# Weight tiles laid out in memory as they lie on chip, in a kernel of two transformer blocks

## The chip, the cores and the metric

The kernel runs on one core of a Trainium2 chip. The metric is the time of one execution on the device in microseconds; the time before is the median of three executions. A profile was taken of one more execution.

## What is computed

Everything is float32. Two blocks follow each other on a sequence of 256 tokens of width 1024, the first with 256 context tokens beside them.

```python
def first_block(x, c, ctx, c_ctx, w_mod, b_mod, ...):
    for layer in range(2):
        mod_l = silu(c) @ w_mod[layer] + b_mod[layer]      # six rows of 1024: shift, scale, gate, twice
        mod_c = silu(c_ctx) @ w_mod[layer] + b_mod[layer]
        ...
        y_lat, y_ctx = _mixer_ab(...) if layer == 0 else _mixer_c(...)
        x = _layernorm(ALPHA * x + g1 * y_lat, ...)
        f_lat = _peer(x * (1 + sc2) + sh2, peer_wq[layer], peer_keys[layer], peer_u[layer], peer_v[layer])
        x = _layernorm(ALPHA * x + g2 * f_lat, ...)
        ...                                                # the same for the context in layer 0
def second_block(x, w_in, ...):
    proj = rms_norm(x) @ w_in                              # gMLP, LRU and SSD branches, and gates
    merged = sum(gate_i * (branch_i(proj) @ w_branch_i))
    x = x + merged @ w_out
    x = x + relu(rms_norm(x) @ w_mlp_up) ** 2 @ w_mlp_down
    return rms_norm(x)
```

`_peer` picks for each token and each of 8 heads the 16 best of 16384 experts, takes their rows of `peer_u` for a dot product with the token, and adds their rows of `peer_v` weighted by the result.

## The kernel before, in words

The program is a chain of stages, each closed by a barrier of all engines (`stage`, L54 to L61). A stage writes one program for each engine, and the engines meet through semaphores.

All large weights go through one class, `Weights` (L77 to L125). It holds `weight_slots`, two slots of [128, 8, 512] numbers, 16 KB in each of 128 partitions and 2 MB together. `weight_plan` (L2152) lists every product in the order of execution as (name, matrix, columns, blocks of rows). `tiles` (L89) cuts an entry into tiles of 1024 rows by 512 columns; the tile's row number k*128+p goes to partition p, piece k. So one tile is read as 8 pieces of 512 numbers, 2 KB, for each partition, and the pieces of a partition lie 128 rows of the matrix apart. There are 92 tiles, one of which (the last of `ab_qkv`) has 256 columns. `load` (L106) issues one DMA on SP's queue for one tile; its semaphore is `loaded[slot]`.

`stage_linear` (L128) multiplies. SP loads tile i+2 when the matmuls of tile i are done (`mm_done`, L239 to L248), so a load has the matmuls of tile i+1 to come in. The plan runs on over the borders of stages, so the first two tiles of the next product are on their way when a stage ends. Where a product has four or more tiles of full width, one block of rows and no side work, the engines run a hardware loop over pairs of tiles, and SP's address is worked out from the loop's register (L241 to L244). That is `b_mlp1` with 8 tiles, for example. `stage_linear` can also carry side work (`side`), lists of small programs for each engine that are put between the matmul groups; SP issues the loads of the side work first (L233 to L235), before any weight load of that stage, but behind those issued in the stage before. Such side work is the LRU convolution (`conv_parts`, L1734, in `b_lg`), the LRU itself (`lru_parts`, L1770, in `b_za`), the gMLP (`gmlp_parts`, L1686, in `b_xbc`), the SSD convolution (`conv_parts` in `b_z`), the SSD (`ssd_parts`, L1856, in `b_g`) and the gates (`gate_parts`, L2037, in `b_wc`). `conv_parts` loads four rows of taps and one of biases, one number to a piece (L1744, L1745), and VectorE waits for all five.

`Modulation` (L384 to L462) forms the rows of `c @ w_mod`: each tile is multiplied by two columns only, 8 matmuls of 128x512, VectorE adds the bias, and SP stores the two rows to memory (L454). The order of SP for tile i (L448 to L456) is: wait for the matmuls, load tile i+2, wait for VectorE, store the rows of tile i, load the bias of tile i+2. At its end SP waits until all stores have landed (L458; in the first stage L497 comes after it). It runs in four stages: alone in `mod0` with 4 tiles (L484; SP also loads the constants and x there, ahead of tile 3), and spread over the work of `mlstm` (8 tiles), `attn` (4) and `gla` (8, L1419).

```python
            self.weights.load(sp, i + 2)

            sp.wait_ge(self.taken, i + 1)
            at = self.first + i * BANK
            sp.dma_start(self.mod_rows[:, at:at + BANK], self.rows[:, i % 2, :]).then_inc(self.stored[i % 2], 16)
            bias(i + 2)
```

The expert stages (`stage_peer`, L1127) use the two weight slots as a ring of 8 rows for the gathers of `peer_u` (L1182), and a ring of their own for `peer_v` (L1187); each of the 1536 gathers, issued by GpSimd, takes 128 rows of 4 KB. No weight tile is in flight then: the plan has a `None` there, and `begin` (L115) starts it anew in the layer norm behind.

Of the kernel before, what the change touches and what calls it, by code (L numbers as in the profile page):

```python
# [9 lines left out]
F32 = mybir.dt.float32  # L10
# [4 lines left out]
P = 128  # L15
D = 1024
KC = D // P
# [4 lines left out]
BANK = 512  # L22
# [8 lines left out]
def ds(start, size):  # L31
    return bass.ds(start, size)


class Stage:


    def __init__(self, nc, name, ctx):
        self.nc, self.name, self.ctx, self.sems = nc, name, ctx, []
# [6 lines left out]
    def sb(self, name, shape, dt=F32):  # L46
        return self.ctx.enter_context(self.nc.sbuf_tensor(f"{self.name}_{name}", shape, dt))
# [28 lines left out]
class Weights:  # L76
# [11 lines left out]

    def tiles(self, entry):  # L89

        _, w, n_cols, kb = entry
        rows = w.rearrange("(b k p) n -> b p k n", p=P, k=KC)
        return [(rows[b], n0, min(BANK, n_cols - n0)) for n0 in range(0, n_cols, BANK) for b in range(kb)]

    def ahead(self, i):

# [6 lines left out]
            at += 1  # L103
        return None

    def load(self, sp, i, n0=None):  # L106

        tile = self.ahead(i)
        if tile is None:
            return  # L110
        rows, first, width = tile
        slot = (self.n + i) % 2
        sp.dma_start(self.slots[:, slot, :, 0:width], rows[:, :, ds(first if n0 is None else n0, width)]).then_inc(self.loaded[slot], 16)

    def begin(self, sp):  # L115

# [11 lines left out]
def stage_linear(nc, name, weights, act_t, tiles, out, feature=False, func=None, side=None, rows=None):  # L128
# [2 lines left out]

    planned, w, n_cols, kb = weights.plan[weights.at]
    assert planned == name, (planned, name)
    n_tok = tiles[-1][0] + tiles[-1][1]
    full, tail = divmod(n_cols, BANK)
# [11 lines left out]
    def groups(width):  # L149

        if feature:
            return [(f, P, n_tok, f // per_bank, f % per_bank * n_tok) for f in range(width // P)]
        return [(m, size, width, m, 0) for m, (_, size) in enumerate(tiles)]
# [7 lines left out]
    with stage(nc, name) as st:  # L161
# [5 lines left out]
        parts = side(st) if side else []  # L167

        def do(engine, eng, at):
            if at < len(parts) and engine in parts[at]:  # L170
                parts[at][engine](eng)
# [49 lines left out]
        def run(eng, one):  # L221

            if pairs:
                with eng.Fori(0, pairs) as i:
                    for s in range(2):
                        one(i * 2 + s, i * (2 * BANK) + s * BANK, BANK, s, i)
            for t in rest:
                one(t, t * BANK, tail if t == full else BANK, t % 2, t // 2)

        with nc.Block() as block:  # L230
            @block.sync
            def _(sp):
                for part in parts:  # L233
                    if "sync" in part:
                        part["sync"](sp)  # L235
                if rows:
                    rows.load(sp, rows_loaded)
                looped = max(pairs - 1, 0)
                if looped:  # L239
                    with sp.Fori(0, looped) as i:  # L240
                        for s in range(2):  # L241

                            sp.wait_ge(mm_done, i * 2 + (s + 3))
                            weights.load(sp, s + 2, i * (2 * BANK) + (s + 2) * BANK)  # L244
                for i in range(2 * looped, steps):

                    sp.wait_ge(mm_done, i + 3)
                    weights.load(sp, i + 2)  # L248
                if rows:

                    sp.wait_ge(rows_loaded, 16 * len(rows.pairs))
                    rows.there = True

            @block.tensor
            def _(pe):
                pe.sem_inc(mm_done, 2)

                def one(t, n0, width, half, turn):
                    for b in range(kb):
                        i = t * kb + b  # L260
                        multiply(pe, i, width, i // 2 if isinstance(i, int) else turn, half, b, t)
                run(pe, one)
                for at in range(steps * len(groups(BANK)), len(parts)):
                    do("tensor", pe, at)

            @block.scalar
            def _(act):
                act.sem_inc(act_out, 2)  # L268

                def one(t, n0, width, half, turn):  # L270
                    per = kb * len(groups(BANK))
                    if side:
                        for at in range(t * per, (t + 1) * per):
                            do("scalar", act, at)
                    empty(act, act_out, t * kb + kb, n0, width, half, False, t)
                run(act, one)
                for at in range(steps * len(groups(BANK)), len(parts)):
                    do("scalar", act, at)

            @block.vector  # L280
            def _(dve):
                dve.sem_inc(dve_out, 2)  # L282
                if both:
                    run(dve, lambda t, n0, width, half, turn: empty(dve, dve_out, t * kb + kb, n0, width, half, True, t))
                for at in range(len(parts)):
                    do("vector", dve, at)
# [96 lines left out]
class Modulation:  # L383
# [3 lines left out]


    def __init__(self, nc, st, weights, name, silu_c, bias, mod_rows, first, banks):
        planned, _, n, _ = weights.plan[weights.at]  # L390
        assert planned == name, (planned, name)
        self.nc, self.weights, self.silu_c, self.banks = nc, weights, silu_c, banks
        self.tiles = n // BANK
        self.bias, self.mod_rows, self.first = bias, mod_rows, first
        self.bias_sb = st.sb("mod_bias", [2, 2, BANK])
        self.rows = st.sb("mod_rows", [2, 2, BANK])
        self.used, self.taken = st.sem("mod_used"), st.sem("mod_taken")
        self.bias_loaded = [st.sem(f"mod_bias_loaded{s}") for s in range(2)]
        self.stored = [st.sem(f"mod_stored{s}") for s in range(2)]
        self.link_sem = st.sem("mod_chain")  # L400
        self.links = 0
# [1750 lines left out]
def weight_plan(a):  # L2152


    plan = []

    def some(w, *parts):
        for name, at, n in parts:
            plan.append((name, w[:, at:at + n], n, 1))

    some(a["w_mod"][0], ("mod0_first", 0, 2 * D))
    qkv = 4 * M_W + 16
    some(a["ab_w_in"][0], ("ab_v", 2 * M_W, M_W), ("ab_qk", 0, 2 * M_W), ("ab_o", 3 * M_W, M_W), ("ab_qkv", qkv, A_Q + 2 * A_KV))
    some(a["w_mod"][0], ("mod0_rest", 2 * D, 4 * D))
    some(a["w_mod"][1], ("mod1_first", 0, 2 * D))
    some(a["ab_w_out"][0], ("ab_out", 0, D))
    some(a["peer_wq"][0], ("l0_peer_q", 0, HALVES * P))
    plan.append(None)
    ck, cv = H_C * P, H_C * DV_C
    some(a["gla_w_in"][0], ("c_q", 0, ck), ("c_k", ck, ck), ("c_v", 2 * ck, cv), ("c_g", 2 * ck + cv, cv))  # L2170
    some(a["w_mod"][1], ("mod1_rest", 2 * D, 4 * D))
    some(a["gla_w_out"][0], ("c_out", 0, D))
    some(a["peer_wq"][1], ("l1_peer_q", 0, HALVES * P))
    plan.append(None)
    za, xb, lg, z, xbc, dt, g = 0, 2 * D, 3 * D, 4 * D, 5 * D, 7 * D, 7 * D + S_HEADS
    some(a["w_in_2"][0], ("b_xb", xb, D), ("b_lg", lg, D), ("b_za", za, 2 * D))
    some(a["w_branch_b_2"][0], ("b_wb", 0, D))
    some(a["w_in_2"][0], ("b_xbc", xbc, 2 * D), ("b_z", z, D), ("b_g", g, 3 * D))
    some(a["w_branch_a_2"][0], ("b_wa", 0, D))
    some(a["w_branch_c_2"][0], ("b_wc", 0, D))  # L2180
    some(a["w_out_2"][0], ("b_out", 0, D))
    some(a["w_mlp_up_2"][0], ("b_mlp1", 0, 4 * D))
    plan.append(("b_mlp2", a["w_mlp_down_2"][0], D, 4))
    return plan
# [174 lines left out]
    }  # L2359


def build(nc, a, const_d, out):
    mod_rows = nc.dram_tensor("mod_rows", [DEPTH, 2, 6 * D], F32, kind="Internal").ap()

    def row(layer, context, chunk):
# [11 lines left out]
    with ExitStack() as ctx:  # L2377
        sb = buffers(nc, ctx)
        consts = {k: sb(f"const_{k}", list(v.shape)) for k, v in const_d.items()}
        x = sb("x_tiles", [P, TT, D])  # L2380
        weights = Weights(nc, ctx, weight_plan(a))
        landed = [ctx.enter_context(nc.semaphore(f"row_landed{k}")) for k in range(TOPK)]
        silu_c = sb("silu_c", [P, KC, 2])
        stage_conditions(nc, weights, a["c"], a["c_ctx"], silu_c)
# [4 lines left out]
        with ExitStack() as c1:  # L2389
# [14 lines left out]
            with ExitStack() as c2:  # L2404
                keys_t = buffers(nc, c2)("l0_keys_t", [P, HALVES + 4, P])
                with ExitStack() as c3:
                    sb = buffers(nc, c3)
                    keys = sb("l0_keys", [P, HALVES, P])
                    rows = NormRows(sb, "l0_ln1", [((0, 1), row(0, True, 2)), ((2, 3), row(0, False, 2))], ln(0, 0), mods(0, 3))
# [3 lines left out]
            with ExitStack() as c2:  # L2413

                rows = NormRows(buffers(nc, c2), "l0_ln2", [((0, 1), row(0, True, 5)), ((2, 3), row(0, False, 5))], ln(0, 1), mods(1, 0))
                stage_residual_norm(nc, "l0_ln2", x, y, both, rows, weights=weights, turn=(ident, h, h_t))
            mixer_c(nc, weights, consts, a, h, h_t, y, mod_args[1])
            with ExitStack() as c2:
                keys_t = buffers(nc, c2)("l1_keys_t", [P, HALVES + 4, P])
                with ExitStack() as c3:  # L2420
                    sb = buffers(nc, c3)
                    keys = sb("l1_keys", [P, HALVES, P])
                    rows = NormRows(sb, "l1_ln1", [((2, 3), row(1, False, 2))], ln(1, 0), [((2, 3), row(1, False, 4), row(1, False, 3))])
# [3 lines left out]
            with ExitStack() as c2:  # L2427
                rows = NormRows(buffers(nc, c2), "l1_ln2", [((2, 3), row(1, False, 5))], ln(1, 1))
# [20 lines left out]
```

## Time and profile before

| | |
|---|---|
| median of 3 executions | 4336.35 us (4330.54 to 4346.75) |
| the profiled execution | 4338.26 us |
| its span, first to last instruction | 4336.4 us |
| mean granted clock of TensorE | 0.893 |
| TensorE matmuls busy | 3253.2 us |
| VectorE busy | 1875.8 us |
| GpSimd busy | 1439.1 us |
| read from memory | 1025.19 MB, 237 GB/s over the span |

The table gives averages over stages with different limits. What a transfer is worth is read where an engine waits for it, so the rows below are those of the queues, of the waits that name a transfer, and of the few places where a weight tile or a load behind it is waited for.

### The profile page before, as it was taken

What the parts mean: (1) busy time and instruction counts of PE and PEld (TensorE: products, weight loads), DVE (VectorE), ACT (ScalarE), POOL (GpSimd) and SP (SyncE); (2) the same over time, 40 slices, a digit from 0 to 9 for tenths busy, and PEclk for the clock granted to TensorE, in tenths of its full rate; (3) what the DMA queues carried; (4) which work ended last, traced back from release to release, by engine and by line L of the source; (5) the groups of instructions that cost most, each with busy time, mean ns of one, the idle gap of its engine ahead of it and who ended that gap; (6) DMA issues with size and microseconds to landing.
All of it is one profiled execution on the core that took longest, in us unless ns stands there. A gap on an engine that the chain in (4) does not pass through costs nothing. (4 is left out here: it accounts for less than half of the span.)

```text
span 4336.4 us, 27553 instructions
## 1 busy us (share of the span) xinstructions
PE 3253.2 (75%) x8452; PEld 1517.4 (35%) x8452; DVE 1875.8 (43%) x4661; ACT 693.6 (16%) x1660; POOL 1439.1 (33%) x1540
## 2 busy tenths in 40 slices
PE   6878769477677777777667796577777767988888
PEld 2343334222232222223224243422222244644573
DVE  1024630765656565565532073565666423132200
ACT  0022310111211112112110221112121113021100
POOL 0000000566666666666640000366666600000000
PEclk8988979799899998998988887799989989998999
DMA  4223221799999999999981233599999953433233
GB/s 170 69 78 117 81 87 39 287 365 376 364 359 370 380 365 368 369 373 372 366 322 41 78 126 114 218 368 382 368 371 367 368 178 126 131 98 116 103 130 126
DMA packets 355215, 1028.10 MB, mean 237 GB/s; under 512 B 53492, under 2 KB 58100, under 8 KB 355060
## 3 DMA queue, kind: packets, MB, share of 16 engines
q0 software_dynamic: 221184, 805.40, 48.2%
q1 hardware_dynamic: 131824, 217.57, 14.7%
q10 hardware_dynamic: 2068, 3.47, 0.2%
q8 instruction: 63, 1.03, 0.1%
q14 instruction: 76, 0.62, 0.0%
HBM read 1025.19 MB, written 1.15 MB: 237 GB/s over the span
## 5 line engine op out<-in xcount | busy, mean ns | idle before, releaser
L1223 PE MATMUL l_peer_experts_acc<-l_peer_experts_ring,h_t 128*128 128x512 f32 x3072 | 1562.7, 651 | 606.1 <-DMA l_peer_experts_ring<-in_peer_v,l_peer_experts_picks 264.3
L1182 POOL DMA_INDIRECT weight_slots<-in_peer_u,l_peer_experts_picks x768 | 719.6, 937 | 1547.3 <-DVE l_peer_experts_picks L1335 1304.1
L1370 DVE SCALAR_TENSOR_TENSOR weight_slots<-weight_slots,l_peer_experts_h 128x1024 f32<-128x1024 f32 x768 | 935.2, 1218 | 657.9 <-DMA weight_slots<-in_peer_u,l_peer_experts_picks 564.5
L1223 PEld LDWEIGHTS l_peer_experts_acc<-l_peer_experts_ring,h_t 128*128 128x128 f32 x3072 | 589.2, 204 | 1550.2 <-issue 975.2
L1187 POOL DMA_INDIRECT l_peer_experts_ring<-in_peer_v,l_peer_experts_picks x768 | 719.3, 937 | 500.7 <-issue 220.2
L1248 ACT ACTIVATE h_t<-const_ident,l_peer_experts_wgt 128x128 f32<-128x128 f32 x768 | 229.5, 387 | 212.8 <-issue 130.4
L190 PE MATMUL l_peer_q_acc<-h_t,weight_slots 128*128 128x512 f32 (+1 forms) x512 | 171.1, 498 | 5.3 <-DVEq L282 5.3
L1234 ACT ACTIVATE l_peer_experts_soft<-l_peer_experts_best,l_peer_experts_low 128x16 f32<-128x16 f32 x48 | 14.8, 307 | 754.5 <-issue 495.6
L190 PEld LDWEIGHTS l_peer_q_acc<-h_t,weight_slots 128*128 128x128 f32 x512 | 100.1, 196 | 75.8 <-issue 62.4
L190 PE MATMUL b_mlp_acc<-weight_slots,b_up 128*128 128x512 f32 x256 | 111.7, 599 | 12.1 <-DVEq L282 12.1
L1258 ACT ACTIVATE l_peer_experts_gel<-l_peer_experts_dots 128x16 f32<-128x16 f32 x48 | 10.4, 216 | 684.5 <-issue 418.2
L190 PE MATMUL b_mlp_acc<-b_h_t,weight_slots 128*128 128x256 f32 x512 | 112.5, 383 | 2.2 <-ACTq L268 2.2
L190 PEld LDWEIGHTS b_mlp_acc<-b_h_t,weight_slots 128*128 128x128 f32 x512 | 98.3, 192 | 16.3 <-ACTq L268 2.6
L190 PE MATMUL b_g_acc<-weight_slots,b_h_t 128*128 128x512 f32 x192 | 88.1, 613 | 12.6 <-ACTq L268 12.6
L209 DVE COPY l_peer_q_t<-l_peer_q_acc 128x512 f32 (+1 forms) x16 | 8.2, 553 | 174.7 <-PE l_peer_q_acc L190 174.7
L616 PE MATMUL l_ln_turned<-const_ident,h_tiles 128*128 128x128 f32 x80 | 18.8, 413 | 75.4 <-DVE h_tiles L595 75.4
L190 PEld LDWEIGHTS b_mlp_acc<-weight_slots,b_up 128*128 128x128 f32 x256 | 49.2, 193 | 74.1 <-issue 74.1
L1234 ACT ACT_TABLE_LOAD x44 | 56.5, 1283 | 55.5 <-issue 55.0
L1370 DVE DVE_READ_ACCUMULATOR weight_slots<-weight_slots,l_peer_experts_h 128x1 f32 x768 | 63.3, 82 | 1.1 <-issue 1.1
L190 PE MATMUL ab_qk_acc<-h_t,weight_slots 128*128 128x512 f32 x128 | 58.2, 618 | 5.3 <-DVEq L282 5.3
L1195 PE MATMUL l_peer_experts_scores<-l_keys_t,l_peer_q_t 128*128 128x128 f32 x192 | 32.3, 297 | 38.1 <-DVE l_peer_experts_picks L1335 33.7
L2331 DVE TENSOR_TENSOR b_up<-b_up 128x8192 f32<-128x8192 f32 x1 | 8.7, 8693 | 119.2 <-PEq L61 119.2
(424 smaller groups left out, 3293.9 us busy)
## 6 DMA issues: line engine op xcount, KB each, us to landing
weight_slots<-in_w_mod SPq DMA_DIRECT2D x24, 2048.0 KB, 8.2
weight_slots<-in_w_in SPq DMA_DIRECT2D x20, 2048.0 KB, 7.9
weight_slots<-in_peer_wq SPq DMA_DIRECT2D x8, 2048.0 KB, 8.0
weight_slots<-in_w_mlp_up SPq DMA_DIRECT2D x8, 2048.0 KB, 7.8
weight_slots<-in_w_mlp_down SPq DMA_DIRECT2D x8, 2048.0 KB, 7.7
weight_slots<-in_peer_u,l_peer_experts_picks POOLq DMA_INDIRECT x768
l_peer_experts_ring<-in_peer_v,l_peer_experts_picks POOLq DMA_INDIRECT x768
weight_slots<-in_gla_w_in SPq DMA_DIRECT2D x6, 2048.0 KB, 7.9
```

The lines of the kernel that those rows point to most:

```text
L190: last = nc.tensor.matmul(acc[0:rows, half, bank, col:col + cols], lhs, rhs, start=(b == 0 and k == 0), stop=(b == kb - 1 and k == KC - 1))
L209: ins = nc.vector.tensor_copy(dst, src)
L616: last = nc.tensor.transpose(ps[:, i % 4, k, :], src, ident)
L1182: pool.indirect_dma_start(u_ring[:, k % RING, :], None, u, bass.IndirectOffsetOnAxis(ap=picks[:, b % 4, k:k + 1], axis=0)).then_inc(landed ...
L1187: pool.indirect_dma_start(v_ring[:, k % RING, :], None, v, bass.IndirectOffsetOnAxis(ap=picks[:, (b - 1) % 4, k:k + 1], axis=0)).then_inc( ...
L1195: last = nc.tensor.matmul(sc[:, step % 2, i, :], q_t[:, t, 2 * head + i, :], k_t[:, 2 * head + i, :], start=True, stop=True)
L1223: last = nc.tensor.matmul(acc[:, c * BANK:(c + 1) * BANK], diag[:, step % 2 * TOPK + k, :], v_ring[:, k % RING, c * BANK:(c + 1) * BANK], ...
L1234: nc.scalar.activation(soft[:, p, :], best[:, :], ACT.Exp, bias=low[:, p:p + 1], accum_out=tot[:, p:p + 1]).then_inc(soft_out, 1)
L1248: scaled = nc.scalar.activation(diag[:, step % 2 * TOPK + k, :], ident, ACT.Copy, scale=wgt[:, step % 2, k:k + 1])
L1258: nc.scalar.activation(gel[:, b % 2, :], dots[:, b % 2, :], ACT.Gelu).then_inc(gelu_done, 1)
L1370: nc.vector.scalar_tensor_tensor(row, row, 1.0, hp[:, :], ALU.mult, ALU.mult, accum_out=dots[:, b % 2, k:k + 1]).then_inc(dotted, 1)
L2331: stage_ops(nc, "b_sq", lambda link: link(nc.vector.tensor_tensor(up[:, :, :], up[:, :, :], up[:, :, :], ALU.mult)))
```

## The change

The host lays every matrix of the plan out anew and gives it to the kernel as an input of its own, `laid_<name>_full` of shape [tiles, 128, 8, 512] and, where the columns are no multiple of 512, `laid_<name>_tail`. A tile is then 2 MB in a row in memory, and each partition's share of it 16 KB in a row. `load` copies such a tile into the slot with one DMA, as before. In the hardware loop the tile is found by its number. The old inputs stay, and some are still read (the gate columns of `ab_w_in`, the low-rank columns of `gla_w_in`, the dt columns of `w_in_2`). The order of tiles, of loads and of waits is unchanged.

```diff
     def tiles(self, entry):
-        _, w, n_cols, kb = entry
-        rows = w.rearrange("(b k p) n -> b p k n", p=P, k=KC)
-        return [(rows[b], n0, min(BANK, n_cols - n0)) for n0 in range(0, n_cols, BANK) for b in range(kb)]
+        _, full, tail, n_cols, kb = entry
+        found = [(full[i], BANK) for i in range(n_cols // BANK * kb)]
+        return found + ([(tail[b], n_cols % BANK) for b in range(kb)] if n_cols % BANK else [])
...
-    def load(self, sp, i, n0=None):
+    def load(self, sp, i, looped=None):
         tile = self.ahead(i)
         if tile is None:
             return
-        rows, first, width = tile
+        source, width = tile
+        if looped is not None:
+            source = self.plan[self.at][1][ds(looped, 1)].rearrange("o p k n -> (o p) k n")
         slot = (self.n + i) % 2
-        sp.dma_start(self.slots[:, slot, :, 0:width], rows[:, :, ds(first if n0 is None else n0, width)]).then_inc(self.loaded[slot], 16)
+        sp.dma_start(self.slots[:, slot, :, 0:width], source).then_inc(self.loaded[slot], 16)
...
-                            weights.load(sp, s + 2, i * (2 * BANK) + (s + 2) * BANK)
+                            weights.load(sp, s + 2, i * 2 + (s + 2))
...
+    plan = []
+    for entry in weight_plan({name: np.asarray(value) for name, value in inputs.items()}):
+        if entry is not None:
+            name, w, n, kb = entry
+            w = w.reshape(kb, KC, P, n)
+            parts = []
+            if n >= BANK:
+                parts.append(("full", w[..., :n // BANK * BANK].reshape(kb, KC, P, n // BANK, BANK).transpose(3, 0, 2, 1, 4).reshape(-1, P, KC, BANK)))
+            if n % BANK:
+                parts.append(("tail", w[..., n // BANK * BANK:].transpose(0, 2, 1, 3)))
+            laid = {}
+            for part, value in parts:
+                arrays[f"laid_{name}_{part}"] = np.ascontiguousarray(value)
+                laid[part] = nc.dram_tensor(f"laid_{name}_{part}", value.shape, F32, kind="ExternalInput").ap()
+            entry = (name, laid.get("full"), laid.get("tail"), n, kb)
+        plan.append(entry)
```

## Rows read from the trace of the kernel before

**Rows 1.** The page: busy times, rate in 40 slices, packets, queues (packets, MB, share).
```profile
PE 3253.2 (75%) x8452; PEld 1517.4 (35%) x8452; DVE 1875.8 (43%) x4661; ACT 693.6 (16%) x1660; POOL 1439.1 (33%) x1540
...
GB/s 170 69 78 117 81 87 39 287 365 376 364 359 370 380 365 368 369 373 372 366 322 41 78 126 114 218 368 382 368 371 367 368 178 126 131 98 116 103 130 126
DMA packets 355215, 1028.10 MB, mean 237 GB/s; under 512 B 53492, under 2 KB 58100, under 8 KB 355060
...
q0 software_dynamic: 221184, 805.40, 48.2%
q1 hardware_dynamic: 131824, 217.57, 14.7%
...
q8 instruction: 63, 1.03, 0.1%
q14 instruction: 76, 0.62, 0.0%
```

**Rows 2.** Windows: length, busy of five engines (instructions), PE clock, DMA share, GB/s.
```profile
790.00:2240.00 1450.00, 1048.68 (x2146) 408.19 (x2147) 852.35 (x2199) 253.51 (x669) 952.44 (x1017) 0.91 0.96 369
20.00:24.00 4.00, 4.00 (x11) 0.85 (x10) 0.00 (x0) 0.00 (x0) 0.00 (x0) 1.00 1.02 407
...
32.00:36.00 4.00, 4.00 (x6) 0.64 (x5) 0.00 (x0) 0.00 (x0) 0.00 (x0) 0.50 0.95 349
4060.00:4066.00 6.00, 6.00 (x16) 2.65 (x15) 0.00 (x0) 0.00 (x0) 0.00 (x0) 1.00 0.97 345
```

**Rows 3.** DMA issues: tile and source, queue, count, KB each, median us to landing.
```profile
weight_slots<-in_w_mod SPq DMA_DIRECT2D x24, 2048.0 KB, 8.2
...
weight_slots<-in_w_mlp_up SPq DMA_DIRECT2D x8, 2048.0 KB, 7.8
...
const_sel<-constant_sel SPq DMA_DIRECT2D x1, 128.0 KB
```

**Rows 4.** Waits of SP's own queue: us in total, times, longest.
```profile
SPq L113 <- PE b_mlp_acc L190: 190.8, 14, 16.2
...
SPq L458 <- DMA mod_rows<-mlstm_mod_rows: 6.9, 1, 6.9
...
SPq L497 <- DMA mod_rows<-mod_mod_rows: 6.3, 1, 6.3
SPq L458 <- DMA mod_rows<-attn_mod_rows: 6.2, 1, 6.2
```

**Rows 5.** Waits of TensorE and VectorE that name a transfer of SP's queue.
```profile
PE mod_mod L415 <- DMA weight_slots<-in_w_mod: 14.6, 2, 10.4
...
PE gla_logits L1440 <- DMA gla_bias<-in_gla_gate_b: 10.0, 1, 10.0
...
PE b_xbc_mix L1703 <- DMA b_xbc_b_s<-in_gmlp_b_s: 4.2, 1, 4.2
...
DVE b_sxc L1751 <- DMA b_z_conv_b<-in_ssd_conv_b: 44.8, 1, 44.8
```

**Rows 6.** Timeline of mod0: start, us, what, idle time before it and its releaser.
```profile
10.39 16.69 PE L415 MATMUL mod_mod<-weight_slots,silu_c 128*2 128x512 f32 x32 [10.39 <-DMA weight_slots<-in_w_mod]
...
31.32 16.46 PE L415 MATMUL mod_mod<-weight_slots,silu_c 128*2 128x512 f32 x32 [4.25 <-DMA weight_slots<-in_w_mod]
```

**Rows 7.** Timeline at the end of mlstm.
```profile
387.45 0.39 SPq L113 DMA_DIRECT2D weight_slots<-in_w_mod  x1
...
388.17 0.23 SPq L454 DMA_DIRECT2D mod_rows<-mlstm_mod_rows  x1
...
397.09 0.49 DVE L1021 TENSOR_TENSOR attn_rot<-ab_qkv,const_cos 128x320 f32<-128x320 f32 x1 [4.88 <-PEq L61]
```

**Rows 8.** The b_z stage: issues of L1744 (ns min/median/max), then its timeline.
```profile
L1744 SPq DMA_DIRECT2D b_z_conv_w<-in_ssd_conv_w x4: 368/1364/4198, 3788.0 to 3794.1; - x4
...
3799.58 5.26 DVE L1751 TENSOR_SCALAR b_sxc<-b_sxr,b_z_conv_w,b_z_conv_b 128x256 f32<-128x256 f32 x16 [44.83 <-DMA b_z_conv_b<-in_ssd_conv_b]
...
3824.16 3.62 ACT L1765 ACTIVATE b_sxc<-b_sxc 128x4096 f32<-128x4096 f32 x1 [19.31 <-DVE b_sxc L1758]
```

More of the change, by code:

```diff
@@ L128, in stage_linear @@
 def stage_linear(nc, name, weights, act_t, tiles, out, feature=False, func=None, side=None, rows=None):
-    planned, w, n_cols, kb = weights.plan[weights.at]
+    planned, _, _, n_cols, kb = weights.plan[weights.at]
     assert planned == name, (planned, name)
@@ L389, in __init__ @@
     def __init__(self, nc, st, weights, name, silu_c, bias, mod_rows, first, banks):
-        planned, _, n, _ = weights.plan[weights.at]
+        planned, _, _, n, _ = weights.plan[weights.at]
         assert planned == name, (planned, name)
@@ L2359, in shape_constants, with build @@
     }
-def build(nc, a, const_d, out):
+def build(nc, a, plan, const_d, out):
     mod_rows = nc.dram_tensor("mod_rows", [DEPTH, 2, 6 * D], F32, kind="Internal").ap()
@@ L2380, in build @@
         x = sb("x_tiles", [P, TT, D])
-        weights = Weights(nc, ctx, weight_plan(a))
+        weights = Weights(nc, ctx, plan)
         landed = [ctx.enter_context(nc.semaphore(f"row_landed{k}")) for k in range(TOPK)]
@@ L2445 @@
     out = nc.dram_tensor("out", [1, SEQ, D], F32, kind="ExternalOutput").ap()
-    build(nc, a, const_d, out)
+    build(nc, a, plan, const_d, out)
     r = run_bass_kernel_spmd(nc, [arrays], core_ids=[0])
```

## The prediction

> **What bounds the kernel now.** I read the page first, then the windows, the waits, SP's own waits, the table of transfers, and last the timeline at the few places where a wait was left. On the page [rows 1] the reader is to see that TensorE is busy 75% of the span, and that GpSimd's queue of gathers (q0) moves 805.40 MB while SP's queue (q1), which carries the weight tiles, moves 217.57 MB and holds the 16 DMA engines for 14.7% of the span. The two do not overlap: the expert stages use the weight slots as their ring. In the longer expert stage the DMA engines are at a share of 0.96 and 369 GB/s for 1450 us [rows 2]. That is gather, which the change does not touch.
>
> Everywhere else TensorE and the chains between engines set the time, and the question is whether it waits for weight tiles. There are 92 tile loads, 91 of them of 2048 KB. One takes 7.8 to 8.2 us from issue to landing [rows 3]; the TensorE step that covers it lasts 190.8/14 = 13.6 us in the MLP [rows 4], and longer where there are more tokens. So some 6 us of cover stand behind nearly every load. Of all waits of TensorE for a transfer outside the expert stages, only one, of the first modulation, names a weight tile: 14.6 us in two pieces [rows 5]. A load that is 1 us quicker gives nothing in the roughly 80 others; what hides it is the matmuls of the tile before.
>
> **What the change does to one load.** Before, a tile is 128 x 8 = 1024 pieces of 2 KB; after, 128 pieces of 16 KB, 8 for each engine. No instruction is added on any engine. In the looped MLP load a register scaled by 2 MB stands where one scaled by 2 KB stood: same count.
>
> The cost of a byte by piece size comes from the queues. SP's queue, almost all 2 KB pieces: 0.147 x 16 x 4336.4 / 217.57 = 46.9 engine-us per MB. The gather queue, 4 KB pieces: 0.482 x 16 x 4336.4 / 805.40 = 41.5 [rows 1]. A tile of 2.097 MB is therefore 2.097 x 46.9/16 = 6.1 us of all 16 engines at 2 KB (the window of one lone tile agrees, 345 GB/s, 2.097/0.345 = 6.1 [rows 2]) and 5.4 us at 4 KB. If the difference is a fixed cost per piece, it halves with each doubling: 46.9, 41.5, 38.8, 37.5, so 4.9 us at 16 KB, a saving of 1.24 us. The other end is no saving, if nothing but bytes counts above 4 KB of what the mixed small pieces in q1 blur. The best 4 us of the trace ran at 407 GB/s [rows 2], which makes 5.15 us and a saving of 0.93. I take **0.9 us per tile**, nearest to that observed rate, and keep 0 and 1.24 for the range.
>
> A rule speaks against so much. The Trainium skill (DMA: Bandwidth & Descriptors, Why small descriptors are slow) puts the cost of a piece at about 3 cycles beside 32 bytes a cycle. By it, as an estimate, 67 cycles per 2 KB become 515 per 16 KB: 3.9% or 0.24 us a tile, and the sum below would be 2.4 us. By that rule 4 KB pieces would gain 2%; the two queues of this trace differ by 11% [rows 1], so the trace does not agree, though q1 also holds small pieces.
>
> The address pattern gives nothing more: w_mlp_up already lies 16 KB apart from row to row and lands in 7.8 us, w_mod, 24 KB apart, in 8.2 [rows 3].
>
> **Where the 0.9 us comes out.** Three kinds of place are open.
>
> *First modulation.* The DMA engines are saturated from the first load on [rows 2]. TensorE starts at 10.39, when tile 1 lands, and again at 31.32 after 4.25 us of idleness, when tile 3 lands [rows 6]. Tile 3 sits behind tiles 1 and 2 and the constants in one queue, so it lands 3 x 0.9 = 2.7 us earlier; of these 0.9 is TensorE's own earlier start and 1.8 shortens the wait, which is over 1.8. **2.7 us.** Tile 4 then has two tiles' matmuls ahead of it and stays hidden.
>
> *Stage ends with modulation.* The last store of modulation rows is issued right behind a weight load on the same queue: at 387.45 the load, at 388.17 the store; VectorE is done at 392.2 and starts the next stage at 397.09 [rows 7]. SP waits 6.2 to 6.9 us for such stores in four stages [rows 4], about what one tile takes to pass; all engines are idle by then, at least 3 us long. Next late after it is the stage barrier, which only moves. **4 x 0.9 = 3.6 us.** The other 20 stores have a step to hide in.
>
> *Small loads behind a tile.* gla_bias (TensorE waits 10.0), gmlp_b_s (4.2) and the ssd convolution's bias (VectorE, 44.8, most of it idle anyway) stand behind a weight tile and start the work that sets the stage's length [rows 5]. In the last one VectorE begins at 3799.58 and ScalarE waits for it until 3824.16, and the stage ends behind ScalarE [rows 8]. **3 x 0.9 = 2.7 us.** The like waits in the lru and gate stages have TensorE's steps as cover and count nothing.
>
> Sum: 2.7 + 3.6 + 2.7 = 9.0 us, ten tile savings. The profiled execution took 4338.26 us (span 4336.4 and 1.9 around it); 4338.3 - 9.0 = **4329.3 us**. It lies 1.9 above the median of 4336.35, so against the median this is -0.2%. The three runs lie 16 us apart; about 0.5% (22 us) is what a measurement of this kernel can tell from no change.
>
> **Rivals.**
>
> *More than the sum.* The clock: after TensorE had stood from 10.39 + 16.69 = 27.08 to 31.32 [rows 6] the granted clock of 32 to 36 us is 0.50, 1.2 GHz, and 6 matmuls begin there where 11 did at 1.00 (2.4 GHz) in 20 to 24 [rows 2]; up to about 36.5 that costs half of 5.2 us, 2.6. A wait of 2.4 us may escape it. And SP: one conv_w DMA holds it 4198 ns where its neighbours take 1364 [rows 8], as if behind the tile's 1024 pieces; with 128 it may not, 2.8 us. With 1.24 per tile: 12.4 + 2.6 + 2.8 = 17.8, 4320.5 us. For: both rows. Against: all three must hold.
>
> *It does not do what it says.* If the copy is cut by its innermost dimension, 512 numbers, the pieces stay 2 KB and the time is 4338. Against: the page has 355215 - 355060 = 155 pieces of 8 KB or more; q8 and q14 have 63 + 76 = 139, and the other 16 fit const_sel, 128 KB in 16 partitions, a tile of several dimensions merged to 8 KB rows [rows 1, 3].
>
> *Slower: 16 KB pieces are slow.* The only such pieces in the trace are q8's, 63 for 1.03 MB, and 0.1% of 16 x 4336.4 us is 1.1 us for each [rows 1]. If a weight piece costs that, a tile takes 8 x 1.1 = 8.8 us, 2.7 more than now, and the same ten places lose 27 us: 4365 us. It decides from 0.78 us a piece (6.2 us a tile) on. Against: that share is rounded, another queue writes those pieces, and 4 KB pieces are cheaper per byte than 2 KB. The Trainium skill (DMA: Bandwidth & Descriptors, Queues, rings and completion order) has each engine finish a whole packet before it turns to another queue, so instruction and ScalarE transfers would wait behind bigger pieces; no row here prices that.
>
> *The gathers move.* Over 180 MB of new inputs change where the expert tables lie. Of the two expert stages the longer has 4 token tiles and 1450 us [rows 2], the other 2, so 2175 us together. If the 369 GB/s rose to the page's best slice, 382 [rows 1], they would shrink by 74: 4255 us; by half of that, 4292; a loss of half that size gives 4366. For: those stages are all DMA. Against: rows are picked at random and 4 KB each, so the place should not matter.
>
> **How the numbers follow.** Forecast 0.52, more than the sum 0.13, no change in the pieces 0.12: all of them lie within 0.5% of the median, 0.77. Gathers faster 0.12: faster by over 0.5%. Slow pieces 0.07 and gathers slower 0.04: slower, 0.11. The range takes the first three with the runs' own spread of 8 us either way, 4312 to 4346, and goes on to 4300 and 4350 for a part of the gather cases, until about 0.19 is left out.
>
> **What would show it.** The packet count falls from 355215 by some 82,000 and q1's share from 14.7% to about 12.8%; weight loads land in about 6.9 us; TensorE's first matmul starts near 9.5 and its wait before tile 3 is near 2.4; SP's waits for the four last stores are about 5.4 to 6.0; the gather window stays at 369 GB/s; TensorE's waits for gla_bias and gmlp_b_s shrink by 0.9. Wrong would be: landings unchanged (pieces not merged), landings over 8.2 us (slow pieces), or a change of more than 20 us, which could only come from the expert stages.

## The result and the profile after

The changed kernel takes 4354.27 us in the median of 21 executions (4333.68 to 4364.31) against 4341.01 (4330.54 to 4351.56) for the kernel before in as many. The ratio is 1.0027, with a 95% interval of 1.0017 to 1.0038. So it is slower by about 0.3%, some 13 us, and lies just above the predicted range, which ended at 4350. The profiled execution took 4354.84 us, its span 4353.0, which is 16.6 us over that of before.

The transfers did what was expected of them. The page, its packets and queues:

```profile
DMA packets 273679, 1028.10 MB, mean 236 GB/s; under 512 B 53492, under 2 KB 58100, under 8 KB 261876
...
q0 software_dynamic: 221184, 805.40, 47.8%
q1 hardware_dynamic: 50288, 217.57, 13.6%
```

Against [rows 1] 81,536 packets are gone, which is 91 x (1024 - 128): all full tiles now move in pieces of 16 KB. SP's queue holds the engines for 13.6% in place of 14.7%. That is 0.147 x 4336.4 - 0.136 x 4353.0 = 45 us, 0.5 us for each of 92 tiles (the prediction expected 12.8%). The page's issues (source, count, KB, us to landing) say much the same. The MLP's tiles landed in 7.7 to 7.8 us before and l_peer_q's in 8.0; now both take 7.4, where 6.9 was expected. The 8.5 is a median over 8 loads, some of which share the queue with the constants:

```profile
weight_slots<-laid_mod_rest_full SPq DMA_DIRECT2D x16, 2048.0 KB, 7.4
weight_slots<-laid_b_mlp_full SPq DMA_DIRECT2D x16, 2048.0 KB, 7.4
weight_slots<-laid_mod_first_full SPq DMA_DIRECT2D x8, 2048.0 KB, 8.5
```

The places of the sum that a view shows all moved the right way. SP's waits for the last stores and, below them, the waits of TensorE and VectorE (us in total, times, longest), against [rows 4, 5]:

```profile
SPq L460 <- DMA mod_rows<-gla_mod_rows: 6.1, 1, 6.1
SPq L460 <- DMA mod_rows<-mlstm_mod_rows: 6.1, 1, 6.1
SPq L499 <- DMA mod_rows<-mod_mod_rows: 5.8, 1, 5.8
SPq L460 <- DMA mod_rows<-attn_mod_rows: 5.6, 1, 5.6
```

```profile
PE gla_logits L1442 <- DMA gla_bias<-in_gla_gate_b: 9.3, 1, 9.3
PE b_xbc_mix L1705 <- DMA b_xbc_b_s<-in_gmlp_b_s: 3.6, 1, 3.6
```

```profile
DVE b_sxc L1753 <- DMA b_z_conv_b<-in_ssd_conv_b: 44.1, 1, 44.1
```

And the two starts of TensorE in mod0, 0.3 and 1.0 us earlier than in [rows 6]:

```profile
10.06 16.51 PE L417 MATMUL mod_mod<-weight_slots,silu_c 128*2 128x512 f32 x32 [10.06 <-DMA weight_slots<-laid_mod_first_full]
...
30.35 16.60 PE L417 MATMUL mod_mod<-weight_slots,silu_c 128*2 128x512 f32 x32 [3.78 <-DMA weight_slots<-laid_mod_first_full]
```

**Where the time went.** I laid the two profiles side by side by the first matmul of each stage. Up to the first `attn_out` matmul of the attention stage the change is 4.7 us ahead (415.1 against 419.8); 13.4 us behind it is at the first operation of the norm that follows (541.8 against 528.4). That is 18.1 us in one stage. Everything after it adds 3.2 us, in pieces of both signs of up to 5 us; the first expert stage, from its first gather to the next stage's first matmul, took 1519.9 us against 1523.6. The first and last starts of the attn_out matmuls, before and then after:

```profile
L972 PE MATMUL attn_out<-ab_qkv,attn_pt x192: 275/275/476, 419.8 to 519.3; 128*128 128x64 f32 x192
```

```profile
L974 PE MATMUL attn_out<-ab_qkv,attn_pt x192: 275/275/477, 415.1 to 533.3; 128*128 128x64 f32 x192
```

The windows of that stage, of before and then of after (the column ahead of the last two is TensorE's granted clock, 0.50 for 1.2 GHz and 1.00 for 2.4; counts of matmuls stand behind the first busy time):

```profile
420.00:430.00 10.00, 10.00 (x26) 4.21 (x26) 3.68 (x15) 2.10 (x8) 0.00 (x0) 0.55 0.00 1
430.00:440.00 10.00, 10.00 (x41) 4.39 (x40) 6.76 (x29) 3.87 (x16) 0.00 (x0) 1.00 0.00 0
```

```profile
420.00:430.00 10.00, 10.00 (x25) 4.27 (x24) 3.45 (x14) 2.10 (x8) 0.00 (x0) 0.50 0.00 1
430.00:440.00 10.00, 10.00 (x23) 4.06 (x22) 3.74 (x15) 2.11 (x8) 0.00 (x0) 0.50 0.00 0
440.00:450.00 10.00, 10.00 (x23) 3.91 (x22) 4.48 (x16) 2.10 (x8) 0.00 (x0) 0.50 0.19 51
450.00:460.00 10.00, 10.00 (x23) 3.70 (x22) 4.15 (x17) 2.11 (x8) 0.00 (x0) 0.50 0.38 161
460.00:470.00 10.00, 10.00 (x31) 4.01 (x30) 4.44 (x20) 3.16 (x12) 0.00 (x0) 0.70 0.00 1
```

Busy time says 10.00 of 10 in both, which misleads; the count says 41 matmuls against 23. TensorE stood at the end of mlstm, and in both records its clock fell to 1.2 GHz while it stood. Before, the clock was low from 394.9 to 429.1, 34 us; after, from 390.8 to 465.9, 75 us. The 41 us more at half speed can cost up to 20 us, and the stage lost 18.1. What differs at the entry is the landing of the last store, as at [rows 7]:

```profile
383.49 0.35 SPq L115 DMA_DIRECT2D weight_slots<-laid_mod_first_full  x1
384.21 0.23 SPq L456 DMA_DIRECT2D mod_rows<-mlstm_mod_rows  x1
...
392.36 0.49 DVE L1023 TENSOR_TENSOR attn_rot<-ab_qkv,const_cos 128x320 f32<-128x320 f32 x1 [4.12 <-PEq L61]
...
395.51 1.12 PE L933 MATMUL attn_turn<-const_ident,attn_qr 128*128 128x128 f32 x4 [9.61 <-DVEq L1037]
```

VectorE waits 4.12 us for the barrier where it waited 4.88, and TensorE stands 9.61 us. The row of before reads:

```profile
400.23 1.12 PE L931 MATMUL attn_turn<-const_ident,attn_qr 128*128 128x128 f32 x4 [10.38 <-DVEq L1035]
```

The theory for the experiments, C: the quicker tiles save what they save, and the stage behind the shortened store is entered with TensorE idle for 0.6 to 0.8 us less, upon which its clock comes back later. The low clock itself is read from the trace; that the shorter idle time brings it is the part to be tested. Rivals: the gathers' tables moved (G), something in other tiles or in the loads within the stage (L), or the first clock record of before was a lucky one (N).

### The profile page after: what moved, and what is told of

Same layout as the page of the kernel before. It is cut to its first block and busy times, and to the rows that moved or that the text cites. A ratio compares the mean times of both kernels' runs of the same rounds, so it can differ in the third digit from the quotient of the medians.

```text
span 4353.0 us, 27553 instructions
## 1 busy us (share of the span) xinstructions
PE 3283.7 (75%) x8452; PEld 1530.0 (35%) x8452; DVE 1875.4 (43%) x4661; ACT 693.5 (16%) x1660; POOL 1439.3 (33%) x1540
## 3 DMA queue, kind: packets, MB, share of 16 engines
q1 hardware_dynamic: 50288, 217.57, 13.6%
## 5 line engine op out<-in xcount | busy, mean ns | idle before, releaser
L1260 ACT ACTIVATE l_peer_experts_gel<-l_peer_experts_dots 128x16 f32<-128x16 f32 x48 | 10.3, 216 | 684.2 <-issue 378.5
```

Of the source, the lines that this page charges most:

```text
L1260: nc.scalar.activation(gel[:, b % 2, :], dots[:, b % 2, :], ACT.Gelu).then_inc(gelu_done, 1)
```

## The experiments

Ratios are to the kernel before on the same chip, with their 95% intervals. Three columns come from the one profiled execution of each kernel: "idle" is TensorE's idle time ahead of its first matmul of the attention stage, "low" the time at 1.2 GHz from the clock's fall in that idle time to its return, "stretch" the time from the first `attn_out` to the first `ab_norm_sq`, all in us. "Clock" is the mean granted clock over the whole kernel, median of the 10 to 23 recorded executions, and behind the stroke that of the kernel before on the same chip. The ratios are as recorded and not quotients of the medians; the two differ by up to 0.0015, most in e9, and where that matters both are given.

| kernel | idle | low | stretch | clock | ratio |
|---|---|---|---|---|---|
| before, first record | 10.38 | 34 | 108.6 | | |
| change, first record | 9.61 | 75 | 126.7 | 0.888 | 1.0027 (1.0017 to 1.0038) |
| e1 change again | 9.63 | 75 | 126.7 | 0.882 / 0.885 | 1.0013 (0.9996 to 1.0030) |
| e2 early tiles only | 10.14 | 61 | 121.3 | 0.886 / 0.885 | 0.9988 (0.9974 to 1.0002) |
| e3 late tiles only | 9.85 | 75 | 126.7 | 0.883 / 0.885 | 1.0026 (1.0011 to 1.0042) |
| e4 change, warm start | 6.49 | 7, then 75 | 136.4 | 0.8815 / 0.885 | 1.0031 (1.0017 to 1.0046) |
| e5 before again | 10.28 | 48 | 114.9 | 0.889 / 0.888 | 0.9995 (0.9984 to 1.0006) |
| e6 change, entry + 0.8 | 10.73 | 85 | 131.0 | 0.8845 / 0.888 | 1.0024 (1.0008 to 1.0039) |
| e7 change, denser | 9.67 | 31 | 110.4 | 0.8915 / 0.888 | 0.9979 (0.9970 to 0.9989) |
| e8 before, denser | 10.43 | 27 | 109.2 | 0.8885 / 0.888 | 0.9989 (0.9977 to 1.0001) |
| e9 change, entry + 0.4 | 10.33 | 48 | 114.4 | 0.8895 / 0.890 | 0.9968 (0.9946 to 0.9990) |
| e10 before, entry + 0.8 | 11.25 | 58 | 119.2 | 0.891 / 0.890 | 0.9988 (0.9971 to 1.0006) |
| e11 only 4 tiles of mod1_first | 9.87 | 75 | 127.5 | 0.8865 / 0.890 | 1.0023 (1.0005 to 1.0041) |
| e12 all but those 4 | 10.32 | 34 | 108.1 | 0.893 / 0.890 | 0.9971 (0.9951 to 0.9991) |

In the kernels without added matmuls the stretch grows with the low time, from 34 and 108 to 85 and 131: the length of the stage is set by when the clock comes back. The clock over the whole kernel is the check on all executions. In e1, e3, e4, e6 and e11, which are above 1.000, it is 0.002 to 0.0035 under that of before; in e7 and e12 it is 0.003 to 0.0035 over it.

**e1.** No edit to the change.

> The changed kernel once more, for its spread and a second clock record. Theory C (clock in attention): in the changed kernel TensorE's granted clock stays at 0.50 in the light half of the attention stage for about 75 us against 34 in the profile of before, which costs 18 to 19 us, while all else is 2 to 9 us quicker. It expects a median of 4349 to 4359 us and, in the profile, at least 65 us at 0.50 from the end of mlstm on; the stretch from the first attn_out matmul to the first ab_norm_sq near 126 us (108.6 in the profile of before, 126.7 in that of the change). Theory G (the gathers' tables moved): the stretch of the first expert stage grows by some 13 us against before; it was 1523.6 us from the first gather to the first c_q matmul before and 1519.9 in the change's profile, so G already looks poor.

The stretch came out the same to a tenth, 126.7 us. The median was 4370.29, but on this chip the kernel before had 4362.68, so only ratios compare. The change is slower here too, by 7.6 us in the medians, but the interval of its ratio reaches 1.000. On G, the expert stage lasted 1533.9 us in this record, 10 us more than in the first record of before, as G would have it. But it goes by the chip and not by the layout: 1533.9, 1532.5, 1535.4 and 1532.3 on the chip of e1 to e4, with e2 leaving most of the new inputs out; 1529.3 and 1534.4 in e5 and e8, the old layout on the next chip; and on the last chip 1523.0 in e10, with the old layout, and 1519.9 and 1521.8 in e9 and e12, with the new. So G is out.

**e2 and e3** split the change in two. Entries of the plan that are left out keep the old source (the code is shortened here; the names of the six early products stand in place of `EARLY`):

```diff
+    for entry, plain in zip(weight_plan(numbers), weight_plan(a)):
+        if entry is not None and not (entry[0] in EARLY):      # e3: entry[0] not in EARLY
+            entry = (plain[0], plain[1], "rows", plain[2], plain[3])
```

> Only the weights up to and with mod0_rest (18 tiles, all before the attention stage) are laid out anew; the rest are read in 2 KB pieces as before. Theory C, if what matters is that the attention stage is entered earlier: as slow as the full change or a few us slower, 4350 to 4362 us, with a long stretch at 0.50 in attention. Theory G (tables moved by new inputs): most of the new inputs are missing, so near the kernel before. Theory L (something late in the kernel or in the attention stage's own tiles is slower with big pieces): 4335 to 4340 us, faster than before by the 5 us won at the start.

> The reverse: weights from mod1_first on (the attention stage's own tiles and all behind) are laid out anew, the first 18 tiles are read in 2 KB pieces. Theory C in the form that the earlier entry decides: attention is entered as before, its stretch stays near 108 us, and the time is 4333 to 4341 us, a few us under before. Theory C in the form that the tiles in the attention stage decide (when they land and when the stores follow): a long stretch at 0.50 and 4350 us or more. Theory G: slower by most of 13 us, with a longer expert stage.

The early 18 tiles may gain (0.9988, the interval reaches over 1.000), the late 74 lose (1.0026). An earlier arrival at the attention stage isn't needed for the loss: e3 arrives when before does, 419.0 against 419.8, and has the long stretch. The second of e3's two forms of the theory held, and e2's expectation of a loss by the earlier entry missed. e2's one record, with 61 us of low clock and a stretch of 121.3, doesn't fit its ratio under 1.000. Its clock over all 12 executions, 0.886 against 0.885, does; one record need not be typical of a kernel's executions.

**e4** fills TensorE's wait at the entry:

```diff
-                    pe.wait_ge(rotated, m + 1)
...
+                    for _ in range(1 if m else 3):
+                        nc.tensor.matmul(ps_t[:, 0, :], ident, qkv[:, 0, 0:BANK], start=True, stop=True)
+                    pe.wait_ge(rotated, m + 1)
```

> The changed kernel with 6 more matmuls of 128x512 on TensorE at the start of the attention stage, while it waits for the rotated rows; what they write is written over. Theory C: TensorE is busy earlier, the clock rises to 1.00 before or soon after the units start, and the 18 us come back and about half of the other low stretch too: 4322 to 4336 us. If the low clock there is not the cause, the time stays at 4350 us or above by the 3 us that the matmuls cost.

A miss. The clock did rise to 1.00 from 395.1 on, fell again at 408.8 in the thin first units, and then stayed down for 75 us. Matmuls ahead of the thin units did not keep it up through them here.

**e5.** No edit to the kernel before.

> The kernel before once more, for a second clock record of it. Four records with new tiles show 1.2 GHz in attention for 61 to 75 us from the fall on and a stretch from first attn_out to first ab_norm_sq of 121.3 to 126.7 us; the one record of before 34 us and 108.6. Theory C says that this difference is the change's doing, so it expects again 105 to 115 us here. Theory N (chance): before has the long stretch as often as the others, and the first record was a lucky one; then 121 to 127 us here, and the 0.13 to 0.27% that the change loses comes from elsewhere. The ratio to before should be 1.000 within 0.0015.

114.9 us is at the upper end of the range that C gave, and under the five records with new tiles so far (121.3 to 136.4). Against N speak the ratios of many executions, e3 and later e11, more than the two records of before: these differ by 6.3 us between themselves, so the stretch of one kernel is not fixed.

**e6** delays the entry by two VectorE operations, **e9** by one, and **e10** does e6's to the kernel before:

```diff
+                    for _ in range(2 if m == 0 else 0):                     # e9: 1
+                        link(nc.vector.tensor_tensor(t1[:, :, :], x1, c, ALU.mult))
                     nc.vector.tensor_tensor(t1[:, :, :], x1, c, ALU.mult)
```

> The changed kernel with two more VectorE operations (the first product of the rotation, made again twice, 0.4 us each) at the entry of the attention stage. If the outcome hangs on when the stage's matmuls fall against the clock's changes (24.9 us from the clock's fall to the first attn_out in before, 24.3 to 24.5 in the others), a delay of 0.8 us gives 25.1 or more, the clock rises early, the stretch falls from 126.7 to 108 to 115 us and the time by 10 to 18 us against the change although work was added. If the entry does not matter: 0.8 us slower than the change, stretch near 127.

> The changed kernel with one more VectorE operation (0.4 us) at the entry of the attention stage; 0.8 us made the stretch longer (131.0 us), against my expectation. If the outcome goes by the distance from TensorE's last work in mlstm to its first in attention (before 10.38 us and stretches of 108.6 and 114.9; with new tiles 9.6 to 9.85 and 121 to 127), this puts the distance at about 10.1 and the stretch between, 112 to 122 us, and the time 3 to 10 us under the change's. If something else in the stage decides, the stretch stays at 125 to 131 us and the time at or 1 us over the change's ratio of 1.001 to 1.003.

> The kernel before with two more VectorE operations (0.8 us) at that entry. If the moment of entry decides, the kernel before can be made slow without touching a load: stretch of 120 us or more and a ratio of 1.002 to 1.004. If the new tiles themselves decide (theory L), it stays at 108 to 116 us and a ratio within 1.000 to 1.001.

e6 missed: 0.8 us more made the stretch 131.0. e9 went the way that was expected, and further: one added operation of 0.4 us, with all 92 tiles in the new layout, took the ratio from the 1.0013 and 1.0027 of the change's two comparisons (on other chips) down to 0.9968. That is 20 to 26 us (15 to 21 by the quotients of the medians), where 3 to 10 were expected. The stretch fell by 12.3 us. Its row and windows, in which the idle time is back where before had it and the clock at 1.00 from 440 on:

```profile
396.44 1.12 PE L933 MATMUL attn_turn<-const_ident,attn_qr 128*128 128x128 f32 x4 [10.33 <-DVEq L1039]
```

```profile
430.00:440.00 10.00, 10.00 (x26) 4.24 (x26) 3.65 (x15) 2.11 (x8) 0.00 (x0) 0.55 0.00 0
440.00:450.00 10.00, 10.00 (x41) 4.36 (x40) 7.39 (x30) 3.85 (x15) 0.00 (x0) 1.00 0.49 184
```

As the loads within the stage are the quick ones here too, they alone do not bring the long stretch. But e9's stretch, 114.4, is no shorter than the 108.6 and 114.9 of before, and its clock is not higher. So the stage does not explain what it is faster than before: 14 us by the ratio, with an interval of 4 to 23, and 7.6 by the medians (4337.89 against 4345.48). The savings of the loads, 5.6 us as summed below, lie in that interval; whether there is more is open. e10 came out as neither of its two theories had it. The one profile shows 58 us of low clock and a longer stretch, 119.2, but the ratio is 0.9988 where 1.002 to 1.004 was expected. I did not manage to make the kernel before slow by a delay, which speaks against the moment of entry as a rule for both kernels.

**e7 and e8** make the first units denser, in the change and in before:

```diff
+                    for _ in range(1 if 1 <= u < 7 else 0):
+                        nc.tensor.matmul(ps_p[:, u % 2, :], ident, qkv[:, 0, 0:BANK], start=True, stop=True)
                     for s in range(keys(units[u][0]) // P):
```

> The changed kernel with one more full matmul of 128x512 ahead of the transposes of units 1 to 6 of the attention stage (what it writes is written over). Theory C: denser work brings the clock to 1.00 within the first 6 units in every execution, the stretch becomes 108 to 115 us, and the time falls by 10 to 16 us against the change. If the clock there does not answer to it, 5 to 10 us slower than the change.

> The kernel before with the same 6 matmuls. Theory C: its clock rose early anyway, so it stays within 6 us of before, and e7 is then faster than this one by the 9 us (bounds 3 and 12) that the loads save: the change's own gain with the clock's outcome made equal. Theory N: both e7 and e8 gain alike, 5 to 15 us, and their difference is the same 0.1 to 0.3% in before's favour as without the extra matmuls.

Both stretches are short, 110.4 and 109.2, and the medians are 4349.47 with the new layout and 4353.26 with the old. With the clock's outcome made equal the change is on the other side: 3.8 us faster, within the bounds of 3 to 12, where 9 were expected; the two ratios' intervals overlap, so the sign is likely rather than sure. With the six added matmuls the new layout is at 0.9979, where it was at 1.0013 and 1.0027 (on other chips) without them: 15 to 21 us, more than the 10 to 16 expected. e7's windows, to be read against the change's above:

```profile
420.00:430.00 10.00, 10.00 (x30) 4.04 (x29) 4.56 (x18) 2.22 (x8) 0.00 (x0) 0.84 0.00 1
430.00:440.00 10.00, 10.00 (x38) 4.15 (x36) 4.91 (x21) 3.16 (x12) 0.00 (x0) 1.00 0.01 2
```

**e11 and e12** put the blame on 4 tiles or on the other 88. The edit is that of e2, with `entry[0] == "mod1_first"` and its opposite.

> Only the 4 tiles of mod1_first (two loaded at the end of mlstm, two in the attention stage) are laid out anew, 4 of 92. Theory C: their one quicker landing at the end of mlstm moves the entry of attention by 0.6 us and brings the whole loss: stretch 121 to 131 us, ratio 1.002 to 1.0045, more than the full change, which has the gains as well. Theory G or any theory of the other 88 tiles: ratio 1.000 within 0.001.

> All tiles but those 4 are laid out anew. Theory C: the distance from mlstm to attention is as before, the stretch 108 to 115 us, and what is left is the gain of the loads: ratio 0.9980 to 0.9992 against before, the best version without more matmuls. If other tiles carry the loss: 1.001 to 1.003.

Both were measured on one chip against the same executions of before, and their intervals lie apart. Four tiles of 92, of which only the second is in flight ahead of the store at mlstm's end, bring the whole loss (1.0023, within the expected 1.002 to 1.0045). Without them the new layout is faster than before: 0.9971, below the expected 0.9980 to 0.9992. That is 12.6 us, 11.1 by the medians, more than the loads' 5.6, which the interval of 4 to 21 includes. Over all 12 executions the clock is 0.0035 under before's in e11 and 0.003 over it in e12. 0.0035 of the clock is 2 x 0.0035 x 4350 = 30 us more at 1.2 GHz, of the size of the 41 us by which the two records differ in this stage. The two other tiles are loaded within the stage; e11 does not separate them from the second, and only e9 speaks against them. TensorE's first row and two windows of the stage, e11 and then e12:

```profile
394.68 1.11 PE L938 MATMUL attn_turn<-const_ident,attn_qr 128*128 128x128 f32 x4 [9.87 <-DVEq L1042]
```

```profile
420.00:430.00 10.00, 10.00 (x22) 3.97 (x22) 3.73 (x15) 2.10 (x8) 0.00 (x0) 0.50 0.00 1
430.00:440.00 10.00, 10.00 (x23) 3.90 (x22) 3.88 (x15) 2.10 (x8) 0.00 (x0) 0.50 0.00 0
```

```profile
394.21 1.11 PE L938 MATMUL attn_turn<-const_ident,attn_qr 128*128 128x128 f32 x4 [10.32 <-DVEq L1042]
```

```profile
420.00:430.00 10.00, 10.00 (x35) 3.70 (x34) 5.77 (x23) 3.16 (x12) 0.00 (x0) 0.85 0.00 1
430.00:440.00 10.00, 10.00 (x41) 4.41 (x40) 7.40 (x30) 4.21 (x16) 0.00 (x0) 1.00 0.30 100
```

e9 and e12 are both faster than the kernel before, by 0.3%, and e7 by 0.2%. Of the three I would keep e7: its executions lie within 11 us of each other (4345.66 to 4356.69), those of e9 and e12 within 48 and 47. That it does not hang on tenths of a microsecond at the entry is my expectation; no run of e7 with a moved entry shows it.

## Why the prediction was wrong

The forecast was 9.0 us faster and it came out some 13 slower.

- **The step that failed** is that of the stage ends: "Next late after it is the stage barrier, which only moves." The barrier at the end of mlstm moved by 0.8 us, and behind it in the attention stage TensorE's clock stayed at 1.2 GHz for 75 us in place of 34. That took 18 us and outweighed all ten savings. That the loss hangs on this place is shown by e11 and e12, and by e9 from the other side. The prediction counted the clock only as a possible gain, in mod0; it did not ask what the entry of the stages behind the four shortened stores does to it.
- **The tile saving was mis-sized:** 0.9 us taken, 0.5 measured from the queue's share, 0.3 to 0.6 in the landings (7.7 to 7.4 and 8.0 to 7.4), 0.5 to 0.8 in the waits where a whole tile stands ahead. The mistake was to take the best window's 407 GB/s: 2 KB pieces had reached it already, and the same window is at 410 after the change. Measured as the sum has it: mod0 1.0 (2.7 forecast), stores 6.9 + 6.8 + 6.3 + 6.2 less 6.1 + 6.1 + 5.8 + 5.6 = 2.6 (3.6), small loads 0.7 + 0.6 + 0.7 = 2.0 (2.7): 5.6 us in place of 9.0. That the measured time lies only 4 us above the range is luck in the sizes: it is made of these 5.6 us and a loss of 18 that the prediction did not have. In mod0 the first tiles came only 0.3 us earlier, where 0.9 was taken. The pair e7 and e8 gave 3.8; e12 gave 12.6, with an interval of 4 to 21.
- **The piece rule** of the Trainium skill (DMA: Bandwidth & Descriptors, Why small descriptors are slow), by which, as an estimate, 0.24 us a tile would be saved, came out too small: 0.5 measured.
- **Right:** that the pieces merge to 16 KB, that most of the loads are hidden (the MLP's step stayed at 191.2/14 = 13.7 us), that the gathers stay as they were, and that 16 KB pieces are not slow. The block of SP by one conv_w DMA stayed, 3865 ns against 4198 (and 4709 against 4340 for the like one in the b_lg stage), so the number of pieces ahead of it is not what holds it.
- **The rivals:** none named this. Slow pieces had the loads slow; they were quick, and it was the quickness that cost. Gathers moved is answered under e1. The sign "a change of more than 20 us, which could only come from the expert stages" was wrong too: e11 and e12 are 25 us apart, most of it (19.4 us in the records) in the attention stage.

What stays open is why the clock comes back late after 9.6 to 9.9 us of idleness and early after 10.3 to 10.4. The table is not monotone: 10.73 gave a stretch of 131.0, the longest without added matmuls, and there is one trace of the stage to a kernel. That e10 did not slow the kernel before fits no simple order by that distance either. What is shown is that four tiles bring the loss, and that in the records it sits in this stage's clock; that the entry switches the clock rests on e9, and e10 does not bear it out.

## What to carry to other kernels

Where TensorE runs thin work (small matmuls and transposes) just behind an idle stretch, its clock can stay at half speed for tens of microseconds, 27 to 85 in these records, and 0.4 us at the entry can go with a change of ratio from 1.001 or more to 0.997. I would judge a change that saves ten times 0.5 us with such a stage made dense in both kernels, as in e7 and e8, or it will be credited or blamed for the clock. A matmul count next to the granted clock, not the busy share, shows it in the profile; and the mean clock of every execution tells whether the one profile is typical.

## What the hardware showed that was not expected

Two profiles of the attention stage with the same instructions differ by 19 us (108.1 in e12, 127.5 in e11), with 34 and 75 us at 1.2 GHz. At 1.2 GHz TensorE's busy time was 10.00 of 10 us in window after window, and the clock did not rise. Six extra matmuls of 128x512 spread over the thin units made the kernel before no slower (0.9989) and the changed one, by the ratios 0.9979 against 1.0013 and 1.0027, 0.3 to 0.5% faster; three at the entry and one for each later token tile made the stretch 136.4 us. Chips also differ in the same kernel: the kernel before had medians of 4341.01, 4362.68, 4358.52 and 4345.48 us over the comparisons, and the first expert stage took 1520 to 1523 us on one chip (e9 to e12) and 1532 to 1535 on another (e1 to e4), with mostly old and mostly new tiles on each.
